# Squares of x by chunk, norms by token tile, and x loaded first in a two-layer diffusion trunk

### What is the reference?

```
def rms_norm(x, g, eps=NORM_EPS):
    xf = x.astype(jnp.float32)
    y = xf * lax.rsqrt(jnp.mean(xf * xf, axis=-1, keepdims=True) + eps)
    return (y * g.astype(jnp.float32)).astype(x.dtype)
...
def modulate(x, shift, scale):
    return x * (1 + scale) + shift
...
    for l in range(DEPTH):
        mc = adaln(c_ctx[None], mod_w[l], mod_b[l])      # silu(c_ctx) @ mod_w + mod_b, six rows of 1024
        ml = adaln(c, mod_w[l], mod_b[l])
        hc = modulate(rms_norm(xc, norm1_g[l]), mc[:, None, 0], mc[:, None, 1])
        hl = modulate(rms_norm(xl, norm1_g[l]), ml[:, None, 0], ml[:, None, 1])
        oc, ol = mixer(hc), mixer(hl)                    # even or odd: input projection, heads, output projection
        xc = xc + mc[:, None, 2] * oc
        xl = xl + ml[:, None, 2] * ol
        hc2 = modulate(rms_norm(xc, norm2_g[l]), mc[:, None, 3], mc[:, None, 4])
        hl2 = modulate(rms_norm(xl, norm2_g[l]), ml[:, None, 3], ml[:, None, 4])
        f = moe(concatenate([hc2, hl2]), ...)            # router, shared expert, 6 of 64 experts per token
        xc = xc + mc[:, None, 5] * f[:128]
        xl = xl + ml[:, None, 5] * f[128:]
```

### Which lines change?

The output projection's VectorE loop signals each finished chunk of x; ScalarE squares that chunk, and VectorE adds the squares of chunks 0 to 6 into one. TensorE then sums with two matmuls in place of eight for the even norms. All norms scale and modulate the prompt's tile first and signal it by itself, and the projection and the router wait tile by tile. x is loaded ahead of the first weights, the sums of norm 1 stand ahead of the first modulation rows on TensorE, and the first row's turning stands ahead of the last. The barrier behind the output projection is gone.

```diff
             for n, src in enumerate(pieces):
-                if n == RING:
+                if n == 0:
                     sp.dma_start(xT[:, :, :], w["xT"]).then_inc(sem("x_loaded"), 16)
...
                 pe.wait_ge(sem("start_loaded"), 80)
+                norm(1)
                 pe.wait_ge(sem("cond_ready"), 1)
                 for s in range(2):
                     mod_rows_part(0, s, 6 - s, range(4))
-                norm(1)
-                for s in range(2):
-                    turn_mods(0, s, 7, 2 * J * s, mod_rows[s]).then_inc(sem("mods_turned"), 1)
+                    if s:
+                        turn_mods(0, 0, 7, 0, mod_rows[0]).then_inc(sem("mods_turned"), 1)
+                turn_mods(0, 1, 7, 2 * J, mod_rows[1]).then_inc(sem("mods_turned"), 1)
 
             def norm(n):
 
-                pe.wait_ge(sem("squares_ready"), n)
-                for c in range(J):
-                    last = mm(bank[1][:, 0:NTOK], C["ones"], squares[:, c, :], c == 0, c == J - 1)
+                if n % 2:
+                    pe.wait_ge(sem("squares_ready"), n // 2 + 1)
+                    for c in range(J):
+                        last = mm(bank[1][:, 0:NTOK], C["ones"], squares[:, c, :], c == 0, c == J - 1)
+                else:
+                    pe.wait_ge(sem("squares_summed"), (J - 2) * n // 2)
+                    mm(bank[1][:, 0:NTOK], C["ones"], squares[:, 0, :], True, False)
+                    pe.wait_ge(sem("chunk_squared"), J * n // 2)
+                    last = mm(bank[1][:, 0:NTOK], C["ones"], squares[:, J - 1, :], False, True)
                 last.then_inc(sem("sumsq_ready"), 1)
 
+            def tile_normed(n, t):
+                pe.wait_ge(sem("h_ready"), 2 * (n - 1) + min(t, 1) + 1)
+
             def projection(l):
-                pe.wait_ge(sem("h_ready"), 2 * l + 1)
...
                     for t in range(TILES):
+                        if i == 0:
+                            tile_normed(2 * l + 1, t)
...
                 pe.drain().then_inc(sem("ring_released"), 1)
-                end_phase()
 
             def router(l):
-                pe.wait_ge(sem("h_ready"), 2 * l + 2)
                 pe.wait_ge(sem("parts_loaded"), 64 * l + 64)
                 for t in range(TILES):
+                    tile_normed(2 * l + 2, t)
...
             def norm(n):                                   # ScalarE
                 if n == 1:
                     act.wait_ge(sem("x_loaded"), 16)
-                else:
-                    act.wait_ge(sem("x_ready"), n - 1)
-                f(squares, xT[:, :, :], ACT.Square).then_inc(sem("squares_ready"), 1)
+                elif n % 2:
+                    act.wait_ge(sem("x_ready"), n // 2)
+                if n % 2:
+                    f(squares, xT[:, :, :], ACT.Square).then_inc(sem("squares_ready"), 1)
                 act.wait_ge(sem("sumsq_ready"), n)
...
                 load(m_bias_buf, rows_of(w["router_bias"][l]), sem("parts_loaded"))
-                end_phase()
+                for j in range(J):
+                    act.wait_ge(sem("x_chunk"), J * l + j + 1)
+                    f(squares[:, j, :], xT[:, j, :], ACT.Square).then_inc(sem("chunk_squared"), 1)
...
                 dve.wait_ge(sem("start_loaded"), 80)       # VectorE, modulation(0)
-                dve.wait_ge(sem("mods_turned"), 2)
-                add_bias(0, 0, 2)
 
             def norm(n):                                   # VectorE
...
                 dve.wait_ge(sem("rstd_ready"), n)
-                link(tt(squares, xT[:, :, :], rstd[:, :].unsqueeze(1).broadcast_to([P, J, NTOK]), ALU.mult))
-                for j in range(J):
-                    for c, a, b in ((0, 0, P), (1, P, NTOK)):
+                for c, a, b in ((0, 0, P), (1, P, NTOK)):
+                    scaled = rstd[:, a:b].unsqueeze(1).broadcast_to([P, J, b - a])
+                    link(tt(squares[:, :, a:b], xT[:, :, a:b], scaled, ALU.mult))
+                    if n == 1 and c == 0:
+                        dve.wait_ge(sem("mods_turned"), 2)
+                        add_bias(0, 0, 2)
+                    for j in range(J):
                         last = ts(hT[:, j, a:b], squares[:, j, a:b], mods[:, 3 * which + 1, j, c:c + 1], ALU.mult,
                                   mods[:, 3 * which, j, c:c + 1], ALU.add)
-                last.then_inc(sem("h_ready"), 1)
+                    last.then_inc(sem("h_ready"), 1)
...
                 for j in range(J):                         # VectorE, output_projection
+                    if j >= 2:
+                        dve.wait_ge(sem("chunk_squared"), J * l + j)
+                        if j > 2:
+                            dve.wait_ge(sem("squares_summed"), (J - 2) * l + j - 2)
+                        tt(squares[:, 0, :], squares[:, 0, :], squares[:, j - 1, :], ALU.add)\
+                            .then_inc(sem("squares_summed"), 1)
                     dve.wait_ge(sem("out_ready"), J * l + j + 1)
                     for c, a, b in ((0, 0, P), (1, P, NTOK)):
                         last = stt(xT[:, j, a:b], bank[j][:, a:b], mods[:, 2, j, c:c + 1], xT[:, j, a:b], ALU.mult,
                                    ALU.add)
-                last.then_inc(sem("x_ready"), 1)
-                dve.wait_ge(sem("x_ready"), 2 * l + 1)
-                end_phase()
+                    last.then_inc(sem("x_chunk"), 1)
+                dve.wait_ge(sem("x_chunk"), J * (l + 1))
```

More of the change, by code:

```diff
@@ L373, in _ @@
                     load_experts(sp, l)
-            sp.wait_ge(sem("x_ready"), 2 * LAYERS)
+            sp.wait_ge(sem("x_ready"), LAYERS)
             sp.dma_start(outs["yT"], xT[:, :, :]).then_inc(sem("stored"), 16)
@@ L2011, in projection @@
                     for t in range(TILES):
+                        if k == 0:
+                            dve.wait_ge(sem("h_ready"), 2 * (2 * l + 1))
                         if k % 2 == 0:
@@ L2385, in router @@
                     nc.vector.memset(g_x[b], 0.0)
-                dve.wait_ge(sem("h_ready"), 2 * l + 2)
+                dve.wait_ge(sem("h_ready"), 2 * (2 * l + 2))
                 link(tt(m_from, tile_cols, token_col.broadcast_to([P, TILES]), ALU.add))
@@ L2588, in experts @@
                 last.then_inc(sem("x_ready"), 1)
-                dve.wait_ge(sem("x_ready"), 2 * l + 2)
+                dve.wait_ge(sem("x_ready"), l + 1)
                 end_phase()
```

### Where does the old version spend its time?

One profiled execution on the slowest core, in us unless ns is written; L12 is line 12 of the kernel. 1 busy time (PEld: TensorE's weight loads), 2 busy tenths in 40 slices (PEclk: granted clock), 3 DMA queues, 4 the chain that ended last, 5 costly groups with the idle time before them and its releaser, 6 DMA issues.

```text
span 2522.8 us, 37334 instructions
## 1 busy us (share of the span) xinstructions
PE 2063.3 (82%) x15513; PEld 1416.7 (56%) x15513; DVE 795.7 (32%) x1674; ACT 373.1 (15%) x851; POOL 333.0 (13%) x380
## 2 busy tenths in 40 slices
PE   4997899998788888889836998677878888988882
PEld 2445577778655556556523445666755555655551
DVE  1134345562321111111133465555241111111114
ACT  1002322220111111111100124111011111111110
POOL 0000233440011111111100000232001111111100
PEclk8997889998789999999977999788879999999996
DMA  7542222213249999999980122000036999999994
GB/s 305 215 152 73 84 95 96 69 69 105 92 154 412 390 403 394 407 410 398 397 338 34 67 84 76 1 2 10 8 124 221 415 397 403 401 403 403 385 385 180
DMA packets 122402, 571.21 MB, mean 226 GB/s; under 512 B 26352, under 2 KB 30064, under 8 KB 70768
## 3 DMA queue, kind: packets, MB, share of 16 engines
q1 hardware_dynamic: 85392, 496.07, 50.1%
q0 software_dynamic: 26624, 56.67, 5.9%
q10 hardware_dynamic: 10208, 15.95, 1.8%
HBM read 564.36 MB, written 46.20 MB: 242 GB/s over the span
## 4 chain that ended last, share of the span: by engine, by line
PE 55%; DMA 27%; DVE 10%; issue 3%; ACT 1%; PEld 1%; SPq 1%; ACTq 0%; PEldq 0%; POOL 0%; DVEq 0%; POOLq 0%
PE bank L648 51%; DMA ring<-in_exp_w_up 16%; DMA ring<-in_exp_w_down 7%; DVE arena L1810 5%; DMA mixed<-choice_rows 2%; PEld bank L648 1%; PE bank L1277 1%; DVE mixed L1810 1%; DVE hT L1815 1%; PE bank L793 1%; DVE xT L1818 1%; PE bank L897 1%; DMA rope<-in_rope 1%; SPq L356 1%; DMA ring<-in_exp_w_gate 0%
## 5 line engine op out<-in xcount | busy, mean ns | idle before, releaser
L648 PE MATMUL bank<-ring,arena 128*64 128x256 f32 (+4 forms) x5264 | 890.5, 434 | 148.4 <-DMA ring<-in_exp_w_up 65.7
L648 PEld LDWEIGHTS bank<-ring,arena 128*64 128x64 f32 (+2 forms) x5264 | 539.2, 151 | 445.4 <-issue 351.2
L1824 DVE COPY arena<-bank 128x512 f32<-128x512 f32 (+3 forms) x291 | 153.5, 532 | 828.3 <-PE bank L648 453.4
L648 PE MATMUL bank<-arena 64*64 64x64 f32 (+8 forms) x5972 | 335.4, 242 | 52.5 <-DVE arena L1810 37.1
L648 PEld LDWEIGHTS bank<-arena 64*64 64x64 f32 (+3 forms) x5972 | 300.1, 152 | 110.4 <-issue 80.4
L648 PE MATMUL bank<-ring,hT 128*128 128x512 f32 (+2 forms) x672 | 267.1, 555 | 20.3 <-DVE hT L1815 18.2
L648 PEld LDWEIGHTS bank<-ring,hT 128*128 128x128 f32 x672 | 127.3, 197 | 159.9 <-issue 138.8
L2620 POOL TENSOR_TENSOR arena<-arena,consts 64x256 f32<-64x256 f32 x144 | 113.4, 787 | 763.9 <-DVE arena L1824 388.7
L2634 POOL DMA_INDIRECT choice_rows<-arena x76 | 76.3, 1004 | 695.2 <-DVE arena L1824 695.2
L2628 POOL DMA_INDIRECT arena<-token_rows,arena x76 | 77.8, 1023 | 589.3 <-DVE arena L1814 558.5
L1818 DVE SCALAR_TENSOR_TENSOR arena<-bank,arena 128x256 f32<-128x256 f32 (+2 forms) x90 | 45.0, 500 | 343.1 <-PE bank L648 342.8
(11 more groups left out here) (169 smaller groups left out, 1429.2 us busy)
## 6 DMA issues: line engine op xcount, KB each, us to landing
ring<-in_exp_w_gate SPq DMA_DIRECT2D x128, 1024.0 KB, 10.2
ring<-in_exp_w_up SPq DMA_DIRECT2D x128, 1024.0 KB, 11.5
ring<-in_exp_w_down SPq DMA_DIRECT2D x128, 1024.0 KB, 11.8
ring<-in_mod_w SPq DMA_DIRECT2D x48, 1024.0 KB, 6.0
ring<-in_od_w_in SPq DMA_DIRECT2D x14, 1024.0 KB, 8.0
arena<-choice_rows POOLq DMA_DIRECT2D x4, 3072.0 KB, 14.2
ring<-in_ev_w_in SPq DMA_DIRECT2D x10, 1024.0 KB, 10.2
ring<-in_ev_w_out SPq DMA_DIRECT2D x4, 1024.0 KB, 4.8
```

The costliest lines, as they stand in the source:

```text
L648: return nc.tensor.matmul(out, lhsT, rhs, start=start, stop=stop, **kw)
L1824: return nc.vector.tensor_copy(out, a)
```

### What were the times without the change?

| | before |
|---|---|
| median of 3 runs | 2524.35 us (2521.13 to 2526.58) |
| span of the profiled execution | 2522.8 us |
| TensorE (PE) busy | 2063.3 us, 82% |
| VectorE (DVE) busy | 795.7 us, 32% |
| ScalarE (ACT) busy | 373.1 us, 15% |
| chain that ended last, by engine | PE 55%, DMA 27%, DVE 10%, issue 3%, ACT 1% |
| HBM read | 564.36 MB, 242 GB/s over the span |

### What happened to the run time?

Faster: a run takes 1.3% less time than it did.

The changed kernel takes 2493.55 us (median of 4 runs, 2491.79 to 2497.41) against 2525.47 us of the kernel before on the same chip (4 runs, 2521.13 to 2528.15). The ratio is 0.9871, with a 95% interval of 0.9854 to 0.9889: 1.3% faster, 28 to 37 us. The profiled execution was the longest of the four, 2497.41 us with a span of 2495.6.

A forecast was written before the change was run, and what follows sets the result against it. The bound was taken as a serial chain ScalarE, TensorE, ScalarE, VectorE in five stretches where TensorE waits for a norm, not transfers. Savings of 12.3 + 10 + 5 + 11 = 38 us gave 2486 us, 8 in 10 between 2476 and 2502.

The forecast's parts named there:

- What is left of the sums behind the output projection: Even norms: one update, one chunk's square and one matmul remain, saving 9 us in layer 0, about 6.7 in layer 1.
- The prompt's tile first: Routers and layer 1 input norm: prompt's third ready after about 3.1 of 8.2 us, saving 3.3 per router, 5 there.
- The start: Kernel head: x sums move into idle time before the last weight pieces; first projection at 44 instead of 55.23, 11 us.
- Do the gains reach the end?: Expert weights: they stream from ring slots TensorE releases behind the router, so the stream moves with the gains.
- The strongest way to the other side: Late slots starve the first projection, the transfer-limited expert stream returns the norms' gains: near 2531 us; slower by over 0.2%: 0.03.
- The first half: Of the way to the other side: ring slots released 7 us later starve the first projection.
- The second half: Of the way to the other side: the transfer-limited expert stream gives the norms' gains back as longer waits for weights.
- The sum of 38 us: Whole kernel: 12.3 + 10 + 5 + 11 = 38 us saved, for layer 0, layer 1, its input norm and the start.
- The start's term: Kernel head: first projection estimated at 44 in place of 55.23, counted as 11 us of the total saving.

The follow-up runs named there:

- the second profile: The changed kernel, unaltered, run and profiled again as control on the same chip as the kernel with the whole start put back: 2495.68 us, ratio 0.9872 to the kernel before.

### Why was the prediction right in its main terms and wrong at the start?

The kernel went from 2525.47 to 2493.55 us, ratio 0.9871 (0.9854 to 0.9889); 2486 was forecast, between 2476 and 2502. **The main cause is that two serial chains in front of the routers and projections were moved under matmuls that ran anyway:** the squares and their sums under the output projection, and the modulation of the latent tiles under the prompt tile's matmuls. With the even norms' sums of squares put back alone the kernel lost 20 us (2512.69, ratio 0.9950); with the norm over all tokens put back alone it lost 14 us (2504.26, ratio 0.9926). Together that is 34 us, each known to some 6 us (an estimate from the intervals of the ratios), and the whole change is worth 32.6 (1.29% of 2524).

- *What is left of the sums behind the output projection.* Forecast: one update, one chunk's square and one matmul, 9 and 6.7 us saved. Right in mechanism: from the last update to Ln it is 2.3 us in both layers after, 11.8 and 9.2 before. Of the 9.5 us saved in layer 0, 7.1 are TensorE's (a sum of 0.91 us left behind the last square in place of one of 7.97) and 2.2 ScalarE's (a square of 0.52 in place of 2.76); no run parts the two. The prediction read layer 1 off one execution in which the eight sum matmuls took 5.40 us, at a granted clock of 1.00 of full speed; with the sums put back they took 7.12, at 0.76, so that the saving against that execution is 8.4 us and not 6.7.
- *The prompt's tile first.* Forecast: 3.3 us at each router, 5 us at layer 1's input norm. Right: the norm over all tokens put back costs 3.3 us from Ln to the end of each router and 4.7 us from Ln to layer 1's projection; the other 2.8 of its 14 us stand at the first projection. VectorE works on all tokens for 8 us as ever, but the prompt's matmuls stand in that time.
- *The start.* Forecast: 11 us, the first projection at 44 us. Wrong: it starts at 48.69, 6.5 us earlier, and hardly any of that is from the reorder. With loads and sums put back in the old order and only VectorE's new order at the start kept, it started at 49.35 and the kernel took 2491.45 us (ratio 0.9864), the same as the change within the noise. The step that failed is that the sums of x would fit into idle time ahead of the last weight pieces, at a price of 7 us for ring slots released late; the 11 us themselves were estimated from no row. TensorE's idle time at the head was a wait for the start's small loads, and the sums had to wait for the same loads. With x ahead in the queue these landed at 21.6 us in place of 19.6. ScalarE squared only then, and the sums ran from 24.51 to 31.81. So the modulation rows began at 31.74 in place of 19.59: 12.2 us later, of which 2.0 are the loads, 2.9 the squares and 7.2 the sums. The last weight piece was used at 40.65 in place of 31.62, and the first modulation was ready at 45.97 in place of 46.63. With the rows ahead of the sums, x still first, the last piece was used at 32.46: the sums held the slots back, not the transfer of x. What brought the first projection forward is VectorE's order: it needs 2.7 us from the modulation to the first matmul, and 8.6 before. With the scaling already done when the modulation came but all tokens modulated at once it took 5.3 us (46.22 to 51.52), so some 3.3 are from scaling early and 2.6 from the prompt's tile first.
- *Do the gains reach the end?* Forecast: yes, since TensorE releases the expert weights' slots behind the router. Right for the norms: 17.8 us put back on the path near the routers cost 20 us at the end. For the start it is open: with the whole start as before the kernel took 2496.45 us against 2495.68 for the change on the same chip, with 95% intervals of some 5.5 us to each side.
- *The strongest way to the other side* was that slots released late starve the first projection and the experts give the gains back. The first half did happen, in small: the second block of the first projection now waits 1.7 us for its weights. The second half did not: the 20 and 14 us of the norms show at the end.

The removed barrier has no term of its own. In the profile before, 0.15 us lie between the end of the last update (643.28) and ScalarE's squares (643.43), 0.04 us after; no run took it back alone, so its worth is not shown.

The sum of 38 us was 5 to 6 too high, and that it came so near is in part luck. The start's term was 4.5 us too high at the first projection alone, and perhaps all of its 11 at the end; against it, the sums of squares, forecast at 15.7 us, came to 17.8 on the path and 20 at the end.

### What carries over to other kernels?

When a reduction over a finished tensor stands between two matmul stages, take it apart by the chunks in which the tensor is finished, and let the engines that idle during the first stage do all but the last chunk; price it by what is left behind the last chunk, and let the next stage start on the first tile. Before moving work into "idle" time at the head of an engine's program, follow what that engine releases behind it: here 7 us of sums ahead of the first weights' use, and the wait of 3 us for their squares, made the last weights' use 9 us later and won nothing that could be measured.

### What did the runs show that was not expected?

The same program does not take the same time through the same work. In layer 0's mixer the chain of the changed kernel has the same two groups of 128 matmuls 50.95 us apart in its first profile (430.02 and 480.97) and 48.27 us apart in its second (432.05 and 480.32). Busy time by engine over these two stretches, first profile and second (behind the stretch and its length: TensorE, its weight loads, VectorE, ScalarE, GpSimd; last three columns: granted clock of TensorE as a share of 2.4 GHz, share of DMA time, GB/s):

```profile
430.02:480.97 50.95, 48.72 (x768) 39.31 (x768) 27.51 (x53) 12.69 (x31) 19.61 (x24) 0.90 0.26 90
```

```profile
432.05:480.32 48.27, 45.89 (x768) 36.68 (x768) 27.49 (x53) 12.69 (x31) 19.70 (x24) 0.96 0.28 95
```

With the same 768 matmul instructions the granted clock, which moves between 1.2 and 2.4 GHz, came out at 0.90 and 0.96, and TensorE was busy for 2.8 us more at the lower one. A gain of 6 us ahead of such a stretch can hardly be followed through it in one profile.

A small load took longer when another queue's transfers changed their order. The 16-column load of `cond_in`, first on ScalarE's queue, took 4.28 us before and 6.80 after (6.72 in the second profile); ahead of it, all that differs is that x stands ahead of the weights on the other queue. From the two chains, before and after:

```profile
0.79 4.28 DMA cond_in<-in_cond
```

```profile
0.79 6.80 DMA cond_in<-in_cond
```

The Trainium skill, "DMA: Bandwidth & Descriptors", section "Queues, rings and completion order", says that each DMA engine takes turns between its queues, a whole packet at a time. The traces agree in so far as the small load took 2.5 us longer with another transfer first on the other queue; the packets themselves are not seen in them.
